# Prompt attention: the compressed branch tile by tile, large and small tiles in turn, two banks of sums and two of transposes

### What does this kernel compute?

```python
# cut from the reference; per query block, window 512, causal
s = einsum(q, k_selected) - slope * dist;   o_s = masked_softmax(s) @ v_selected
s_w = einsum(q, k_window) - slope * dist_w; o_w = masked_softmax(s_w) @ v_window
# o_c: the same with 16 compressed keys, one for each block of 64 tokens
o = gates[0] * o_c + gates[1] * o_s + gates[2] * o_w
```

### Which lines change?

The tiles are taken in the order 4, 3, 5, 2, 6, 1, 7, 0, and the units of the two tiles of a pair alternate: (4, head 0), (3, head 0), (4, head 1) and so on. The lag of two rounds stays. Each tile's sums have a bank by size: 7 for tiles 4 to 7, 6 for tiles 0 to 3. The bank for this is taken from the transposes, which have two instead of three (`TURNS`), and a round is split into parts of at most two groups of transposes. The compressed branch is done for one tile at a time: its scores are one more piece of a round in the ring (two tiles in the first two rounds, later ones at the head r = 2 of the pair before), its softmax are ten small operations on VectorE and one on ScalarE, and its transpose is one more group of the tile's first unit. The amount of work in the other two branches stays as it is.

```diff
         dsel, dwin, dcmp, rep, own_head, slopes = (t for _, t in m.prompt_tables)
         loaded = m.prompt_loaded
         nm, rs, fac = sb("nm", [P, SLOTS, 2, 2]), sb("rs", [P, SLOTS, 2]), sb("fac", [P, SLOTS, 2])
-        PTN, TURNS = 6, 3
+        PTN, TURNS = 6, 2
         PT = sb("PT", [P, PTN, 512])
...
          pv_step, pv_done, o_out, vec) = (sem(n) for n in (
              "score_ready", "score_out", "exp_done", "fac_ready", "scaled_dve", "scaled_pool", "turned",
              "pt_act", "pt_dve", "pv_step", "pv_done", "o_out", "vec"))
-        cmp_score, cmp_shifted, cmp_exp, cmp_scaled, cmp_turned, cmp_out, vc_spread, vcp_made = (sem(n) for n in (
-            "cmp_score", "cmp_shifted", "cmp_exp", "cmp_scaled", "cmp_turned", "cmp_out", "vc_spread", "vcp_made"))
-        UNITS = [(i, r) for i in range(TS) for r in range(R)]
+        cmp_shifted, cmp_exp, cmp_scaled, vc_spread, vcp_made = (sem(n) for n in (
+            "cmp_shifted", "cmp_exp", "cmp_scaled", "vc_spread", "vcp_made"))
+        TILE_ORDER = [4, 3, 5, 2, 6, 1, 7, 0]
+        UNITS = [(TILE_ORDER[2 * p + s], r) for p in range(TS // 2) for r in range(R) for s in range(2)]
+        RANK = {i: n for n, i in enumerate(TILE_ORDER)}
+
+        def sums_bank(i):
+
+            return 7 if i >= TS // 2 else 6
         RING, LAG = 4, 2
 
...
         def branches(i):
             return [(0, (i + 1) * P), (WIN_AT, window(i)[1] * P)]
 
+        def cmp_of(e):
+
+            if not 0 <= e < len(UNITS):
+                return None
+            n, r = RANK[UNITS[e][0]], UNITS[e][1]
+            if e < 2:
+                return TILE_ORDER[e]
+            return TILE_ORDER[n + 2] if r == 2 and n + 2 < TS else None
+
+        def scores_of(e):
+
+            return len(pieces(UNITS[e][0])) + (cmp_of(e) is not None) if e < len(UNITS) else 0
+
         first_piece = [0]
-        for i, r in UNITS:
-            first_piece.append(first_piece[-1] + len(pieces(i)))
+        for e in range(len(UNITS)):
+            first_piece.append(first_piece[-1] + scores_of(e))
 
         def score_at(e, j, g):
...
 
         def groups(e):
             s = steps(e)
-            return [s[k:k + 2] for k in range(0, len(s), 2)]
+            return [s[k:k + 2] for k in range(0, len(s), 2)] + ([None] if UNITS[e][1] == 0 else [])
+
+        def cmp_group(e, k):
+
+            return groups(e)[k] is None
 
         first_group = [0]
...
 
             old = e - LAG
             n = len(groups(old)) if 0 <= old < len(UNITS) else 0
-            k = len(pieces(UNITS[e][0])) if e < len(UNITS) else 0
+            k = scores_of(e)
             parts = max((k + 1) // 2, (n + TURNS - 1) // TURNS)
             return [(range(min(k, 2 * j), min(k, 2 * j + 2)), range(n * j // parts, n * (j + 1) // parts)) for j in range(parts)]
...
             def _(pe):
                 def scores(e, j):
                     i, r = UNITS[e]
-                    _, _, _, w, keys, k0, _ = pieces(i)[j]
                     c = score_at(e, j, 0)
                     if c >= RING:
                         pe.wait_ge(score_out, c - 2)
+                    if j == len(pieces(i)):
+                        ct = cmp_of(e)
+                        for h in range(R):
+                            for g in range(G):
+                                half = slice(64 * g, 64 * g + 64)
+                                last = pe.matmul(m.ps[:, (c + g) % RING, h * 16:(h + 1) * 16], m.qT[half, h, ct * P:(ct + 1) * P], m.kcT[half, :],
+                                                 start=True, stop=True)
+                                if h == R - 1:
+                                    last.then_inc(score_ready, 1)
+                        return
+                    _, _, _, w, keys, k0, _ = pieces(i)[j]
                     for g in range(G):
                         half = slice(64 * g, 64 * g + 64)
                         pe.matmul(m.ps[:, (c + g) % RING, :w], m.qT[half, r, i * P:(i + 1) * P], keys[half, k0:k0 + w],
@@ -2263,20 +2296,23 @@
                 def multiply(e, k):
                     i, r = UNITS[e]
                     st = first_group[e] + k
-                    if k == 0 and r == 0 and i:
-                        pe.wait_ge(o_out, i)
+                    if k == 0 and r == 0 and RANK[i] >= 2:
+                        pe.wait_ge(o_out, RANK[i] - 1)
                     wait_for_copy(pe, st)
-                    for s, (_, values) in enumerate(groups(e)[k]):
-                        for g in range(G):
-                            last = pe.matmul(m.ps[64 * g:64 * g + 64, 7, r * P:(r + 1) * P], values[:, g * HD:(g + 1) * HD],
-                                             PT[:, st % PTN, (2 * s + g) * P:(2 * s + g + 1) * P], start=k + s == 0, stop=False,
-                                             skip_group_check=True)
-                    last.then_inc(pv_step, 1)
+                    if not cmp_group(e, k):
+                        for s, (_, values) in enumerate(groups(e)[k]):
+                            for g in range(G):
+                                last = pe.matmul(m.ps[64 * g:64 * g + 64, sums_bank(i), r * P:(r + 1) * P], values[:, g * HD:(g + 1) * HD],
+                                                 PT[:, st % PTN, (2 * s + g) * P:(2 * s + g + 1) * P], start=k + s == 0, stop=False,
+                                                 skip_group_check=True)
+                        last.then_inc(pv_step, 1)
 
                     if k == len(groups(e)) - 1:
                         for g in range(G):
-                            last = pe.matmul(m.ps[64 * g:64 * g + 64, 7, r * P:(r + 1) * P], vcp[:, 4 * g + r, :],
+                            last = pe.matmul(m.ps[64 * g:64 * g + 64, sums_bank(i), r * P:(r + 1) * P], vcp[:, 4 * g + r, :],
                                              cmp_T[:, i, :], start=False, stop=True, skip_group_check=True)
+                            if g == 0 and cmp_group(e, k):
+                                last.then_inc(pv_step, 1)
                         last.then_inc(pv_done, 1)
 
                 def turn(e, k):
@@ -2286,37 +2322,25 @@
                         pe.wait_ge(scaled_pool, e + 1)
                     if st >= TURNS:
                         wait_for_copy(pe, st - TURNS)
+                    if cmp_group(e, k):
+                        i = UNITS[e][0]
+                        pe.wait_ge(cmp_scaled, RANK[i] + 1)
+                        pe.transpose(m.ps[:, 4 + st % TURNS, 0:P], cmp_p[:, i].rearrange("p h b -> p (h b)"), m.ident[:]).then_inc(turned, 1)
+                        return
                     for s, (col, _) in enumerate(groups(e)[k]):
                         for g in range(G):
                             last = pe.transpose(m.ps[:, 4 + st % TURNS, (2 * s + g) * P:(2 * s + g + 1) * P],
                                                 probs[:, slot(e, g), col:col + P], m.ident[:])
                     last.then_inc(turned, 1)
 
-                def cmp_scores():
-
-                    for i in range(TS):
-                        for r in range(R):
-                            for g in range(G):
-                                half = slice(64 * g, 64 * g + 64)
-                                at = (i * R + r) * 16
-                                last = pe.matmul(m.ps[:, 4 + g, at:at + 16], m.qT[half, r, i * P:(i + 1) * P], m.kcT[half, :],
-                                                 start=True, stop=True)
-                    last.then_inc(cmp_score, 1)
+                def spread():
+
                     pe.matmul(m.ps[:, 6, 0:P], rep[:16, :], m.vc[:16, :], start=True, stop=True).then_inc(vc_spread, 1)
-
-                def cmp_turn():
-                    pe.wait_ge(cmp_scaled, 1)
-                    for i in range(TS):
-                        last = pe.transpose(m.ps[:, 4 + i // 4, (i % 4) * P:(i % 4) * P + P],
-                                            cmp_p[:, i].rearrange("p h b -> p (h b)"), m.ident[:])
-                    last.then_inc(cmp_turned, 1)
 
                 pe.wait_ge(loaded, 16 * len(m.prompt_tables))
                 held = []
                 for e in ROUNDS:
                     if e == LAG:
-                        cmp_turn()
-                        pe.wait_ge(cmp_out, 2)
                         pe.wait_ge(vcp_made, 2)
                     for js, ks in schedule(e):
                         for j in js:
@@ -2327,7 +2351,7 @@
                             multiply(*k)
                         held = [(e - LAG, k) for k in ks]
                     if e == 0:
-                        cmp_scores()
+                        spread()
                 for k in held:
                     multiply(*k)
...
 
                 def rows(e, j):
                     i, r = UNITS[e]
+                    if j == len(pieces(i)):
+                        cmp_shift(cmp_of(e), score_at(e, j, 0))
+                        return
                     b, k, col, w, _, _, table = pieces(i)[j]
```

(77 more changed lines are left out.)

### What did one profiled run look like?

How to read it: one execution, slowest core, us unless ns; L and a number is a source line. 1 busy time by engine, 2 the same in 40 slices (tenths; PEclk the granted TensorE clock), 3 DMA queues, 4 the chain that set the end, 5 groups by cost and what they waited for, 6 DMA issues and landing times. The chain is left out here.

```text
span 1827.6 us, 35124 instructions
## 1 busy us (share of the span) xinstructions
PE 1698.1 (93%) x15355; PEld 1526.2 (84%) x15355; DVE 880.4 (48%) x1753; ACT 519.5 (28%) x1051; POOL 331.7 (18%) x303
## 2 busy tenths in 40 slices
PE   5999889969888896899989999999999999999998
PEld 5999879958776774667689998888888889999996
DVE  5970452135444226577743534444444444444447
ACT  5212232121221315566640431111111111111112
POOL 2010031032221004667710020100101011111110
PEclk8989999967898657999989999999999999999999
DMA  4010211110300210000031111111111101111102
GB/s 145 34 38 1 73 50 72 50 45 3 107 4 4 90 70 1 1 2 1 2 99 47 45 37 47 46 47 47 47 47 47 36 34 47 47 47 47 47 23 98
DMA packets 27428, 81.04 MB, mean 44 GB/s; under 512 B 6298, under 2 KB 14090, under 8 KB 21994
## 3 DMA queue, kind: packets, MB, share of 16 engines
q1 hardware_dynamic: 26490, 77.65, 12.6%
q0 software_dynamic: 784, 1.14, 0.2%
HBM read 70.76 MB, written 10.12 MB: 44 GB/s over the span
## 5 line engine op out<-in xcount | busy, mean ns | idle before, releaser
L394 PE MATMUL ps<-mlp_mix_hi,mlp_w_hi 128*128 128x360 f32 (+1 forms) x768 | 252.5, 329 | 0.0
L396 PE MATMUL ps<-mlp_mix_hi,w_lo 128*128 128x360 f32 (+1 forms) x768 | 252.3, 328 | 0.0
L395 PE MATMUL ps<-mixT_lo,mlp_w_hi 128*128 128x360 f32 (+1 forms) x768 | 251.5, 327 | 0.0
L2877 DVE TENSOR_TENSOR x<-x,ps 128x512 f32<-128x512 f32 (+1 forms) x288 | 180.6, 655 | 137.8 <-PE ps L396 137.1
L2857 POOL TENSOR_TENSOR mlp_rect<-mlp_rect 128x360 f32<-128x360 f32 (+1 forms) x96 | 77.5, 807 | 775.5 <-ACT mlp_rect L2799 775.5
L2799 ACT ACTIVATE mlp_rect<-ps 128x360 f32<-128x360 f32 (+1 forms) x96 | 45.5, 474 | 552.2 <-PE ps L396 549.4
L394 PE MATMUL ps<-mlp_w_hi,mlp_hid_hi_lo 128*128 128x512 f32 x512 | 202.1, 395 | 0.0
L396 PE MATMUL ps<-mlp_w_hi,mlp_hid_lo 128*128 128x512 f32 x512 | 202.1, 395 | 0.0
L395 PE MATMUL ps<-w_lo,mlp_hid_hi_lo 128*128 128x512 f32 x512 | 202.1, 395 | 0.0
L2432 POOL TENSOR_SCALAR pa_probs<-pa_probs,pa_fac 128x640 f32<-128x640 f32 (+7 forms) x96 | 158.6, 1665 | 170.2 <-DVE pa_fac L2359 170.1
L2917 DVE TENSOR_TENSOR mlp_hid_lo<-mlp_rect,mlp_hid_hi_lo 128x368 fp32r<-128x368 f32 (+1 forms) x64 | 53.1, 830 | 234.8 <-ACT mlp_hid_hi_lo L2805 234.8
(11 more groups left out here) (496 smaller groups left out, 3435.9 us busy)
## 6 DMA issues: line engine op xcount, KB each, us to landing
w_raw<-in_w_up SPq DMA_DIRECT2D x16, 1024.0 KB, 4.9
w_raw<-in_w_down SPq DMA_DIRECT2D x16, 1024.0 KB, 4.9
feat_raw<-in_w_feat SPq DMA_DIRECT2D x12, 512.0 KB, 3.6
uT<-in_w_token SPq DMA_DIRECT2D x4, 1056.0 KB, 5.0
ck<-in_cache_nsa SPq DMA_DIRECT2D x16, 256.0 KB, 3.2
w_raw<-in_w_out SPq DMA_DIRECT2D x4, 1024.0 KB, 6.1
x<-in_x_prompt SPq DMA_DIRECT2D x4, 1024.0 KB, 8.2
out_y_p<-x SPq DMA_DIRECT2D x8, 512.0 KB, 2.6
```

Source lines behind the costliest of these rows:

```text
L394: pe.matmul(out, lhs[0], rhs[0], start=first, stop=False)
L395: pe.matmul(out, lhs[0], rhs[1], start=False, stop=False)
L396: return pe.matmul(out, lhs[1], rhs[0], start=False, stop=last)
L2877: dve.tensor_tensor(part, part, bank, ALU.add).then_inc(done, 1)
```

### How fast was the old version?

| | |
|---|---|
| median of 3 runs | 1824.43 us (1815.12 to 1825.24) |
| the profiled execution, its own time | 1829.45 us |
| its span in the trace | 1827.6 us, mean granted clock 0.932 |
| TensorE / VectorE / ScalarE / GpSimd busy, of the span | 93% / 48% / 28% / 18% |
| prompt attention in the trace | about 667.5 to 930 us |
| `rows` on VectorE, one operation | 0.69 us (512 columns), 0.35 us (128 columns with a link to the piece before), 0.29 us (128 alone) |
| scaling on GpSimd, mean of one | 3262 ns (1024 columns), 3018 (896), 2632 (768), 1927 (640), 973 (256), 630 (128) |
| VectorE / ScalarE / GpSimd busy, 780 to 915 us | 97 / 88 / 99 of 135 us |

### What happened to the run time?

Change in run time: +3.1%.

| | before | after |
|---|---|---|
| median | 1823.01 us (4 runs, 1815.12 to 1825.24) | 1881.69 us (4 runs, 1876.43 to 1885.36) |
| ratio after / before | | 1.0313, 95% interval 1.0282 to 1.0344 |
| profiled execution, its own time / span | 1829.45 / 1827.6 us | 1885.36 / 1883.4 us |
| first score product of the prompt attention | 667.36 us | 669.41 us |
| first product of the output projection | 936.62 us | 992.74 us |

The kernel became 3.1% slower. The stretch between the last two rows grew from 269.3 to 323.3 us, by 54.0 us; the spans differ by 55.8 us. So the loss lies in the prompt attention, the part that was changed. That the medians differ by 58.7 us and the spans by 55.8 is the spread from one execution to another.

The account below looks back on a forecast made before the run. It took a cycle through GpSimd's scaling of large units to bound prompt attention: periods 246 us, about 258 with fill and drain, some 8 more, 266 against 262.5. Gain and loss cancel: 1828 us expected, between 1800 and 1850.

Parts of the forecast that it names:

- this cycle: Prompt attention: large unit's factors, GpSimd scaling and transposes, with only a small unit's round between; four pairs' periods total 246 us.
- GpSimd's start to the transposes: Period of tiles 6 and 1: GpSimd scales the large unit for 6.7 us, which a small unit's round can't hide.
- transposes to the small unit's scores, TensorE: Period of tiles 6 and 1: about 6.3 us of TensorE after the large transposes begin.
- small scores to GpSimd's next start: Period of tiles 6 and 1: 2.1 us of small scores and row work, then 0.6 us of factors.
- the period: One large and one small unit, tiles 6 and 1: 15.8 us, where the TensorE work is about 12.3.
- lower clock in the gaps: Prompt attention: lower clock, counted together with two transpose banks and small VectorE steps, adds some 8 us.
- with fill and drain: Whole prompt attention stage: the four pairs' 246 us become about 258 us.
- its own fill of 16: Stage start: unit 0 is now large, so the first transpose comes near 684 us, 16 us after the start.
- small costs: Prompt attention: lower clock in gaps, two transpose banks instead of three, and small VectorE steps add some 8 us.
- The front block: Stage start, 668.34 to 696.47 us: the compressed branch standing alone, about 28 us, goes; a fill comes back.
- The way to the other side: Prompt attention: GpSimd not in the cycle, units fill densely, time near 1790 us; faster by over 1% had chance 0.25.

### Why was the prediction wrong?

The forecast was 1828 us, no change, with a range from 1800 to 1850. The measured median is 1881.69 us against 1823.01, slower by 3.1%.

**The main cause** is the new order at a lag of two rounds, in which a large and a small unit alternate. It makes a cycle through three engines. VectorE makes the factors of a large unit behind the scores of the small unit that follows. GpSimd scales the large unit for 6 to 7.2 us. TensorE must transpose it at the start of the next large round, so only a small unit's round hides GpSimd. And TensorE makes the next small unit's scores, on which the next factors wait, only after the whole rest of that large round. With the order set back and all else of the change kept, the kernel took 1826.21 us, 55 us less. With the order kept and one more round of lag, it took 1839.21 us, 42.5 us less. With GpSimd's columns halved, it took 1839.67 us, and the 15 periods between large units 238.9 us in place of 282.5.

**The mechanism was forecast, its size was not.** The prediction named this cycle and put its periods at 14.3 to 16.1 us: 246 us for sixteen, and so 229.9 for the fifteen that lie between sixteen large units. The profile has 282.5 us for fifteen, 18.8 each. These 52.6 us are the miss, which is 53.7 us in the median. The prediction gives the terms of a period only for tiles 6 and 1: 6.3 us of TensorE from the first large transposes on, 2.7 us of small scores, row work and factors, 6.7 us of GpSimd. The profile has four such periods (the forecast's terms add up to 15.7, it says 15.8):

| term | forecast | measured, four periods | mean |
|---|---|---|---|
| GpSimd's start to the transposes | 6.7 | 6.83, 6.84, 6.84, 6.83 | 6.8 |
| **transposes to the small unit's scores, TensorE** | **6.3** | **9.24, 9.62, 7.17, 9.55** | **8.9** |
| small scores to GpSimd's next start | 2.7 | 2.90, 2.90, 2.90, 2.15 | 2.7 |
| the period | 15.8 | 18.97, 19.36, 16.91, 18.53 | 18.4 |

The term that failed is TensorE's 6.3 us. In the pair of tiles 7 and 0 the same stretch lasted 12.14, 10.56 and 10.65 us, and the periods 21.52, 19.93 and 20.02, where the forecast was 16.1. These are the four stretches of tile 6: start and end, length, then busy time and instructions of TensorE, its weight loads, VectorE, ScalarE and GpSimd, then the granted clock (third from the end):

```profile
838.80:848.04 9.24, 8.53 (x93) 6.52 (x93) 3.20 (x11) 6.59 (x14) 2.63 (x3) 1.00 0.01 2
857.78:867.40 9.62, 9.62 (x92) 7.76 (x92) 4.58 (x17) 6.26 (x13) 2.62 (x3) 0.84 0.01 2
877.14:884.31 7.17, 7.17 (x76) 5.57 (x76) 5.43 (x21) 5.83 (x12) 2.88 (x3) 1.00 0.01 2
894.04:903.59 9.55, 9.27 (x84) 7.15 (x84) 3.15 (x10) 6.04 (x12) 2.60 (x3) 0.82 0.01 2
```

Two things are in it that the 6.3 us did not hold. One is work. Even the third stretch, at full clock and without a wait, took 7.17 us. The kernel before had shown as much: its round of tile 6 took 9.35 us, of which the first scores took 1.99, and 7.36 are left. The first stretch is at full clock too; it has 16 more products with the values, the transpose of the compressed branch and a wait of 0.71 us for a copy, and took 9.24 us. The second has 16 compressed scores more, 1.07 us. Such waits are the smaller part: the waits of transposes put down to VectorE's copies sum to 6.6 us in the stage.

The other is the clock. In the period that starts at 927.26 it was granted at 0.50, which is 1.2 GHz, from 934.48 to 939.40, and at 1.00 after that:

```profile
927.26:934.40 7.14, 1.76 (x8) 0.47 (x6) 5.09 (x14) 1.32 (x8) 7.14 (x4) 0.87 0.00 0
934.48:939.40 4.92, 4.92 (x24) 3.02 (x24) 0.31 (x1) 2.85 (x5) 1.64 (x3) 0.50 0.01 3
939.40:947.20 7.80, 7.80 (x92) 6.25 (x90) 4.26 (x22) 4.71 (x11) 0.01 (x1) 1.00 0.00 0
```

TensorE stands (1.76 us of work in 7.14, while GpSimd is busy throughout), then works at half clock, then at full. TensorE is in the cycle, so half of 4.92 us, about 2.5 us, is added to the period. In 8 of the 15 periods the stretch from the transposes to the small unit's scores has a clock of 0.69 to 0.84. One minus the clock, times the length, summed over the eight, gives an estimate of 18 us for the clock; the other 35 of the 52.6 us are left, by subtraction, for work and waits that the forecast had too small. They cannot be divided further, since the prediction gives no terms for the other pairs. The Trainium skill describes such an oscillation (TensorE: Matmul & The Clock Gate, HAM oscillation — how this bites in real kernels): where a wait comes back in every turn of a loop, the clock falls in each and the next block of products starts slow. This trace agrees in part, with the wait on GpSimd in place of a DMA: the clock fell in some periods and not in others. The prediction spoke of "lower clock in the gaps" but gave it, together with the banks and the small VectorE steps, some 8 us for the whole stage.

**The sum around the periods** also slipped. It took sixteen periods for fifteen, and had 258 us "with fill and drain", although 246 and its own fill of 16 are 262 already. The measured ends are 15.3 us from the first score product to GpSimd's first start and 25.5 us from its last start on a large unit to the output projection. With these and the forecast's periods the sum is 270.7 us, and 279 with its 8 us of small costs, against 269.3 for the kernel before. That is a loss of 9 us and not of 54: these slips do not explain the miss.

**The front block.** The prediction took 28 us for what goes and let a fill of 16 us come back, to the first transposes. GpSimd started 15.3 us after the first score product, but the transposes only after 21.4 us (669.41 to 690.81), at a granted clock of 0.57.

**The minor costs were not all minor, but they were not the miss.** Two transpose banks alone in the kernel before cost 9 us (1831.1 against 1822.18). In the old order, with all else of the change, 20 us were gained up to the start of tile 1 and 16.7 given back by the start of tile 7: 12 of them from tile 4 to tile 7, where the two banks alone cost 6. So even without the new order the change brings nothing that can be told from the noise, 1826.21 against 1822.18 us, ratio 1.0012 (0.9993 to 1.0031).

**The way to the other side** that was named, units filling densely near 1790 us, did not occur: GpSimd is in the cycle as the prediction drew it. No variant tried here had a median below that of the kernel before.

What stays open: how the loss divides between the alternation and the start with large tiles, which were only taken back together, and where the 13 us between the kernel with a lag of three (1839.21) and the one in the old order (1826.21) go. The profile with a lag of three shows periods of 17.7 and 20.4 us where VectorE does the compressed softmax and 13.7 to 15.6 where they do not, but that part was not taken out alone.

### What carries over to other kernels?

When the lag of a software pipeline is counted in rounds, it is worth only what the shortest round between producer and consumer lasts. Alternating large and small units balances the sum of the work and halves the cover of the large unit's latency; count the cycle in microseconds, engine by engine, and lengthen the lag with the change of order. Here the longer lag gave back 42.5 us, and the kernel was still 0.8% slower than before. List the work that stands between two links of the cycle instead of taking the average of a round: the stretch forecast at 6.3 us had 7.2 us of products at its shortest. A gap that comes back each period can be charged twice, since TensorE can be slow after it: look in the trace at the clock behind such gaps, and where it falls, price that stretch at 1.2 GHz.

### What did the runs show of the hardware?

After a stand of 5.46 us TensorE worked for 4.92 us at a granted clock of 0.50, with four transposes in 1.09 us where they take 0.65 at full clock; with GpSimd's columns halved, the gap there was 2.58 us and it went on at 1.00. The length of the last gap alone does not tell which it will be: in the changed kernel TensorE went on at 1.00 after one of 3.67 us (at 838.80), and at 0.50 after one of 2.93 us (at 857.78), where it had also stood for 1.06 us shortly before. It was not expected that a stage 80% busy by the matmul rows would meet the lower clock in 9 of 15 periods. And waits on two semaphores, one of VectorE and one of GpSimd, were mostly put down to a VectorE operation that had ended well before, or to none, while the GpSimd work that ended with the wait was hardly named.
